# A decoder layer on eight cores: O tiles behind the convolution, the output projection inside the recurrence, and a new order of the first up blocks

### Which function is being tuned?

```python
h = rmsnorm(x, g_pre_mix) * (1 + sc1) + sh1
z = h @ w_in          # fox q, k, v, gate; mLSTM q, k, v, i, f, o
fox_o = fox_attention(...)                       # 8 heads of 64
mq_c, mk_c = split(silu(causal_dwconv([mq, mk], 4 taps)))
m_h = mlstm_chunkwise(mq_c, mk_c, mv, i_pre, f_pre)   # 4 heads of 128
mlstm_o = sigmoid(mo) * rmsnorm_per_head(m_h) * g_mlstm_head
mix = concat(fox_o, mlstm_o) @ w_out
x = x + gt1 * rmsnorm(mix, g_post_mix)
h = rmsnorm(x, g_pre_ffn) * (1 + sc2) + sh2
u = causal_dwconv(h @ w_up, 3 taps)
y = (silu(ua) * ub) @ w_down
x = x + gt2 * rmsnorm(y, g_post_ffn)             # x: 2048 x 1024 per core
```

### What was edited?

In each half the O tile of chunk i8 - 2 is made behind q/k chunk i8 (before: i8 - 1), and three O tiles stand behind the last q/k chunk. ScalarE's gate exponentials move up to i8 = 6 of the first half, and its last SiLU ahead of the last tanh and the V copies. GpSimd makes the first WK and CD ahead of the last three GP tiles, and each Ym waits for its own GP tile only. The barrier after the recurrence is gone: projection tiles 0 and 1 are issued ahead of the last two Ym transposes, with waits for the banks that they overwrite. The projection's banks become (0, 6, 4), the transposes back use banks 2 and 3, and the first two up chunks are issued block by block around the last two transposes. The banks of up and down are exchanged to fit.

```diff
@@ pool_m
                     for half in range(2):
+                        c0 = half * 8
                         for i in range(8):
-                            n = half * 8 + i
-                            if n + 4 < 16:
-                                pool_wm(n + 4)
-                            ... (the body of pool_gp, for each n)
+                            if c0 + i + 4 < 16:
+                                pool_wm(c0 + i + 4)
+                            if 2 <= i < 7:
+                                pool_gp(c0 + i - 2)
                         if half == 0:
                             pool.wait_ge(s_gca, 4)
                             pool.wait_ge(s_cinit, 8)
-                        else:
-                            pool.wait_ge(s_qk, 16)
-                            pool.wait_ge(s_gp, 16)
-                        c0 = half * 8
                         pool_wk(c0)
-                        pool_vw(c0)
                         pool_cd(c0)
                         pool_wk(c0 + 1)
+                        for i in range(5, 8):
+                            pool_gp(c0 + i)
+                        pool_vw(c0)
+                def pool_gp(t):
+                    sg = SIG[t % 2]
+                    if t == 0:
+                        pool.wait_ge(s_gmb, 16)
+                    pool.wait_ge(s_sig, t + 1)
+                    pool.tensor_scalar(sg, sg, 0.5, 0.5, ALU.mult, ALU.add).then_inc(s_sg, 1)
+                    pool.wait_ge(s_sg, t + 1)
+                    if t >= 8:
+                        pool.wait_ge(s_ym, 4 * (t - 7))
+                    pool.tensor_tensor(GP[:, (t % 8) * 512:(t % 8 + 1) * 512], sg, GMB[:], ALU.mult).then_inc(s_gp, 1)
@@ pe_m
-                            if i8 >= 1:
-                                pe_o(c0 + i8 - 1)
+                            if 2 <= i8 < 7:
+                                pe_o(c0 + i8 - 2)
...
-                        pe_o(c0 + 7)
+                        for i8 in range(5, 8):
+                            pe_o(c0 + i8)
...
-                        pe_yt(c0 + 6)
-                    pe_yt(15)
+                        if half == 0:
+                            pe_yt(6)
@@ act_m (act_gates holds the four exponentials, which stood behind the last SiLU)
                             if i8:
-                                act_tanh(c0 + i8 - 1)
                                 act_silu(c0 + i8 - 1)
+                            if 2 <= i8 < 7:
+                                act_tanh(c0 + i8 - 2)
+                            if half == 0 and i8 == 6:
+                                act_gates()
+                        act_tanh(c0 + 5)
+                        act_tanh(c0 + 6)
+                        act_silu(c0 + 7)
                         act_tanh(c0 + 7)
                         act_v(c0)
                         act_v(c0 + 1)
-                        act_silu(c0 + 7)
...
-                    act_ot(15)
@@ dve_y
-                    dve.wait_ge(s_gp, 8 * (c // 8 + 1))
+                    dve.wait_ge(s_gp, c + 1)
@@ end of the stage
-                end_stage()
@@ up
+            def up_base(w):
+                return 4 * (1 - w % 2)
+            def ups_done(w, blk):
+                if w < 2:
+                    return ((1, 2, 3, 7), (4, 5, 6, 8))[w][blk]
+                return 4 * w + blk + 1
@@ output projection
+                def mix_bank(t):
+                    return (0, 6, 4)[t % 3]
                 def sp_c():
+                    sp.wait_ge(s_ym, 64)
@@ pe_htrans
-                        ii = pe.matmul(PS[6 + t % 2]...
+                        ii = pe.matmul(PS[2 + t % 2]...
@@ pe_c
+                            if t == 1:
+                                pe.wait_ge(s_dn, 16)
+                            if t == 2:
+                                pe.wait_ge(s_sqm, 16)
+                                pe.wait_ge(s_ym, 64)
+                            pe.wait_ge(s_ot, t + 1)
...
                             ii.then_inc(s_ops, 1)
-                        if t >= 3:
+                            if t < 2:
+                                pe_yt(14 + t)
+                        if 3 <= t < 17:
                             pe_htrans(t - 3)
@@ act_c, in tile 0, behind its rstd
+                        if t == 0:
+                            act_ot(15)
@@ pe_u
+                    pe.wait_ge(s_wu[0], 16)
+                    pe.wait_ge(s_x1, 15)
+                    pe_up(0, 0)
+                    pe_up(0, 1)
+                    pe_up(0, 2)
+                    pe_htrans(14)
+                    pe.wait_ge(s_wu[1], 16)
+                    pe.wait_ge(s_x1, 16)
+                    pe_up(1, 0)
+                    pe_up(1, 1)
+                    pe.wait_ge(s_ht, 15)
+                    pe_up(1, 2)
+                    pe_htrans(15)
+                    pe.wait_ge(s_ht, 16)
+                    pe_up(0, 3)
+                    pe_up(1, 3)
+                    for w in range(2, 44):
...
```

More of the change, by code:

```diff
@@ L1047, in act_ot, with act_gates @@
                                    h4(PS[3].bitcast(BF16)[:, 0:512]), AF.Copy).then_inc(s_ot, 1)
+                def act_gates():
+                    act.wait_ge(s_gcd, 13)
+                    act.activation(GE[:, 0:64], GARG[:, 0:64], AF.Exp, bias=kcol[:, 1:2]).then_inc(s_gca, 1)
+                    act.activation(GE[:, 64:128], GARG[:, 64:128], AF.Exp).then_inc(s_gca, 1)
+                    act.activation(GE[:, 128:192], GARG[:, 128:192], AF.Exp, bias=kcol[:, 3:4], scale=2.0).then_inc(s_gca, 1)
+                    act.activation(GE[:, 192:252], GARG[:, 192:252], AF.Exp, bias=kcol[:, 1:2]).then_inc(s_gca, 1)
                 def act_m():
@@ L1221, in pool_wu @@
                 if w >= 4:
-                    pool.wait_ge(s_ups, 4 * (w - 3))
+                    pool.wait_ge(s_ups, ups_done(w - 4, 3))
                 pool.dma_start(out=W[w % 4], in_=d_wup[ch * 128:(ch + 1) * 128, :]).then_inc(s_wu[w % 4], 16)
@@ L1246, in build_nc, with mix @@
                 s_ht = sem("act_ht")
+                def mix_bank(t):
+                    return (0, 6, 4)[t % 3]
+                def mix(t):
+                    return PSALL[:, 512 * mix_bank(t): 512 * mix_bank(t) + 1024]
                 def tile_rows(d, t):
@@ L1278, in pe_htrans @@
                     for c in range(8):
-                        ii = pe.matmul(PS[6 + t % 2].bitcast(BF16)[:, c * 128:(c + 1) * 128], HB[t % 3][:, c * 128:(c + 1) * 128],
+                        ii = pe.matmul(PS[2 + t % 2].bitcast(BF16)[:, c * 128:(c + 1) * 128], HB[t % 3][:, c * 128:(c + 1) * 128],
                                        ident_b, is_transpose=True)
@@ L1291, in pe_c @@
                                 for hf in range(2):
-                                    ii = pe.matmul(PS[2 * (t % 3) + hf], OT[:, kc * 2048 + t * 128: kc * 2048 + (t + 1) * 128],
+                                    ii = pe.matmul(PS[mix_bank(t) + hf], OT[:, kc * 2048 + t * 128: kc * 2048 + (t + 1) * 128],
                                                    WO[:, kc * 1024 + hf * 512: kc * 1024 + (hf + 1) * 512],
@@ L1302, in act_c @@
                             act.wait_ge(s_ops, t + 1)
-                            act.activation(JK[:], PSALL[:, 1024 * (t % 3): 1024 * (t % 3 + 1)], AF.Square, scale=1.0 / 32,
+                            act.activation(JK[:], mix(t), AF.Square, scale=1.0 / 32,
                                            accum_out=SS[:, t:t + 1]).then_inc(s_sq1, 1)
@@ L1319, in act_c @@
                             act.activation(AP(BIGA, 16384, (t - 3) * 128, [[2048, 8], [1, 128]]),
-                                           PS[6 + (t - 3) % 2].bitcast(BF16), AF.Copy).then_inc(s_ht, 1)
+                                           PS[2 + (t - 3) % 2].bitcast(BF16), AF.Copy).then_inc(s_ht, 1)
                 def dve_c():
@@ L1327, in dve_c @@
                                 dve.wait_ge(s_bc, 64)
-                            mix = PSALL[:, 1024 * (t % 3): 1024 * (t % 3 + 1)]
-                            dve.scalar_tensor_tensor(mix, mix, SS[:, 32 + t: 33 + t], BC[0][:], ALU.mult, ALU.mult).then_inc(s_xm, 1)
+                            dve.scalar_tensor_tensor(mix(t), mix(t), SS[:, 32 + t: 33 + t], BC[0][:], ALU.mult, ALU.mult).then_inc(s_xm, 1)
                             if t >= 3:
@@ L1333, in dve_c @@
                             dve.wait_ge(s_xt[t % 4], 16 * (t // 4 + 1))
-                            dve.tensor_tensor(X1[t % 3][:], mix, XT[t % 4][:], ALU.add).then_inc(s_x1, 1)
+                            dve.tensor_tensor(X1[t % 3][:], mix(t), XT[t % 4][:], ALU.add).then_inc(s_x1, 1)
                         if t >= 1:
@@ L1379, in pe_u, with pe_up @@
                 def pe_u():
-                    for w in range(44):
+                    pe.wait_ge(s_wu[0], 16)
[15 more added lines that the diff above has]
+                    for w in range(2, 44):
                         pe.wait_ge(s_wu[w % 4], 16 * (w // 4 + 1))
                         for blk in range(4):
```

(17 more changed lines are left out.)

### Where does the old version spend its time?

One profiled execution on the slowest core, in us unless ns is written; L12 is line 12 of the kernel. 1 busy time (PEld: TensorE's weight loads), 2 busy tenths in 40 slices (PEclk: granted clock), 3 DMA queues, 4 the chain that ended last, 5 costly groups with the idle time before them and its releaser, 6 DMA issues.

```text
span 1022.9 us, 17602 instructions; the slowest of 8 cores (1018.0 to 1023.3 us)
## 1 busy us (share of the span) xinstructions
PE 912.2 (89%) x6070; PEld 468.7 (46%) x6070; DVE 562.5 (55%) x746; ACT 533.3 (52%) x865; POOL 296.8 (29%) x283
## 2 busy tenths in 40 slices
PE   0499999999989679876896999999999999999997
PEld 0144557777744444353443444444444444444443
DVE  6345631221147577685885677777777777222222
ACT  2276359999945455454896544545444454211111
POOL 5000012210024643480464345444444432100000
PEclk9699999999999889997997999999999999999999
DMA  9975029780015002052893354554323221232331
GB/s 186 204 158 134 2 39 137 113 144 3 2 32 135 12 2 41 1 84 83 243 253 123 52 83 74 82 83 69 47 40 42 33 40 62 79 127 102 105 124 62
DMA packets 36164, 87.85 MB, mean 86 GB/s; under 512 B 3696, under 2 KB 3984, under 8 KB 35824
## 3 DMA queue, kind: packets, MB, share of 16 engines
q0 software_dynamic: 21456, 41.59, 26.6%
q1 hardware_dynamic: 14624, 45.15, 13.5%
HBM read 111.12 MB, written 16.79 MB: 125 GB/s over the span
## 4 chain that ended last, share of the span: by engine, by line
PE 72%; ACT 6%; DVE 6%; issue 6%; DMA 4%; another core or an unknown queue 4%; POOL 1%; DVEq 0%; ACTq 0%; SPq 0%; POOLq 0%
PE ps L1389 30%; PE ps L1465 15%; PE ps L449 6%; PE ps L882 6%; PE ps L356 3%; PE ps L466 3%; PE ps L894 3%; PE ps L364 2%; DMA sb_VA<-wada 2%; DVE sb_Ym L1174 1%; ACT sb_jkC L1303 1%; ACT sb_jkC L1311 1%; PE ps L1292 1%; DMA sb_OT<-xT 1%
## 5 line engine op out<-in xcount | busy, mean ns | idle before, releaser
L1389 PE MATMUL ps<-sb_BIGA,sb_AR 128*128 128x512 bf16 x1408 | 305.8, 381 | 0.0
L1422 DVE SCALAR_TENSOR_TENSOR sb_AR<-ps,sb_smalls,sb_AR 128x1024 f32<-128x1024 f32 (+2 forms) x176 | 225.7, 1283 | 87.8 <-ACT sb_AR L1398 78.6
L1389 PEld LDWEIGHTS ps<-sb_BIGA,sb_AR 128*128 128x128 bf16 x1408 | 138.2, 98 | 167.2 <-issue 2.4
L1398 ACT ACTIVATE sb_AR<-ps,sb_smalls 128x1024 f32<-128x1024 f32 x88 | 106.0, 1205 | 158.9 <-PE ps L1389 158.9
L1465 PE MATMUL ps<-sb_wd,sb_G 128*128 128x512 bf16 x704 | 152.1, 379 | 0.0
L554 ACT ACTIVATE sb_ptf<-ps 128x512 bf16<-128x512 f32 (+1 forms) x288 | 135.1, 834 | 2.8 <-PE ps L449 1.9
L1376 POOL TENSOR_TENSOR sb_G<-sb_AR 128x2048 bf16<-128x2048 f32 x22 | 99.7, 4531 | 71.1 <-DVE sb_AR L1422 71.1
L1465 PEld LDWEIGHTS ps<-sb_wd,sb_G 128*128 128x128 bf16 x704 | 68.9, 98 | 83.1
L449 PE MATMUL ps<-sb_AR,sb_KZ 128*128 128x512 bf16 (+1 forms) x320 | 104.2, 345 | 1.3 <-ACT sb_VA L489 0.9
L466 PE MATMUL ps<-sb_VA,sb_ptf 128*128 128x65 bf16 x1088 | 79.4, 193 | 2.0 <-issue 1.6
L1501 DVE SCALAR_TENSOR_TENSOR sb_BIGA<-ps,sb_ssE,sb_BCE 128x1024 f32<-128x1024 f32 x16 | 20.5, 1283 | 109.8 <-ACT sb_ssE L1494 109.8
(11 more groups left out here) (177 smaller groups left out, 1105.6 us busy)
## 6 DMA issues: line engine op xcount, KB each, us to landing
sb_AR<-wup POOLq DMA_DIRECT2D x44, 256.0 KB, 3.9
sb_wa<-wada POOLq DMA_DIRECT2D x36, 256.0 KB, 4.9
sb_OT<-xT SPq DMA_DIRECT2D x4, 2048.0 KB, 16.6
sb_xtC<-x SPq DMA_DIRECT2D x16, 512.0 KB, 5.7
x1s<-sb_x1C SPq DMA_DIRECT2D x16, 512.0 KB, 6.7
sb_BIGA<-x1s SPq DMA_DIRECT2D x16, 512.0 KB, 4.0
out<-sb_BIGA SPq DMA_DIRECT2D x16, 512.0 KB, 2.9
sb_FW<-wfm POOLq DMA_DIRECT2D x24, 256.0 KB, 6.2
```

The lines of the kernel that those rows point to most:

```text
L1389: ii = pe.matmul(PS[4 * (w % 2) + blk], W[w % 4][:, kc * 128:(kc + 1) * 128], hblk(kc, blk), start=(kc == 0), stop=(kc == 7))
L1398: act.activation(ACC[w % 3][:, hf * 1024:(hf + 1) * 1024], PSALL[:, o + hf * 1024: o + (hf + 1) * 1024], AF.Identity, bias=smalls[:, C_FCB ...
L1422: dve.scalar_tensor_tensor(ACC[w % 3][:, lo:hi], PSALL[:, o + lo - sh: o + hi - sh], smalls[:, C_FCW + ch * 3 + tap: C_FCW + ch * 3 + tap ...
```

### How long did it take before?

| what | value |
|---|---|
| median time of 3 runs | 1026.75 us (1025.43 to 1026.8) |
| profiled execution, own time | 1026.1 us |
| its span, slowest core (core 4) | 1023.3 us |
| spans of the eight cores | 1018.0 to 1023.3 us |
| PE busy | 912.2 us (89%) |
| DVE busy | 562.5 us (55%) |
| ACT busy | 533.3 us (52%) |
| POOL busy | 296.8 us (29%) |
| PE share of the chain that ended last | 72% |

### Did it help?

Change in run time: -1.0%.

The kernel before took 1026.78 us and the changed kernel 1015.15 us (medians of four runs each), ratio 0.9898 with a 95% interval of 0.9875 to 0.9922. The forecast was 1013.2 us, range 1007.5 to 1018.5.

What follows compares the result with a forecast made beforehand. TensorE, the busiest engine, was taken as starved at three places around the change; 1.5 + 5 + 8 = 14.5 us, less 1 for unforeseen waits, gave 1026.75 - 13.5 = 1013.2 us, range 1007.5 to 1018.5.

Steps and rivals of the forecast that it cites:

- the 1 us held back for unforeseen waits: Whole kernel: 1 us taken off the 14.5 us sum of the gains, leaving 13.5 us.
- First recurrence: Before the first recurrence: gates' table load and WK move into the convolution, 1.5 us gained; nothing in the second half.
- Start of the projection: Recurrence to output projection: tile 0 follows at once, 5 us gained of 5.4 to 7.4, as the x tile must land.
- Tail: After the last projection tile: six up blocks, 10.4 us, fill TensorE's idle times; 8 us gained after 2 and 0.5 off.
- The shift kept to the end of the projection stage: Output projection: ScalarE paces the rest of the stage, so the 5 us won at its start last to its end.
- The way to the other side: Both convolutions stall 8 us each and late x tiles take back 5 us, giving 1029 us; chance of slower 0.02.

Runs made afterwards that it cites:

- second comparison: The changed kernel itself, nothing edited, run again against the kernel before on another chip: 1014.37 against 1026.49 us, ratio 0.988.
- with two blocks earlier: The changed kernel with the first two blocks of up chunk 0 issued ahead of the transpose of tile 13: ratio 0.9882 to the kernel before.

### Why was the prediction right on the sum and wrong on two of its terms?

**What made the kernel faster.** Most of it is the removed barrier between the recurrence and the output projection: with the barrier alone put back, the kernel was as fast as the one before (ratio 0.9992, 0.9979 to 1.0004; some of that is a lower clock on four cores of that chip), and the gap between the last Ym (VectorE's last output of the recurrence) and the first square (ScalarE's first work on a projection tile) was 8.2 us instead of 1.4 or 1.5. The new order of the first blocks of the up projection (eight matmuls each) gives 3.2 to 4.4 us. The O tiles behind the convolution give at most 1.8, and perhaps nothing: with their order put back the ratio was 0.9893, the changed kernel's. On the four cores whose up stage ran at the full clock the three parts, each put back alone, cost 7.1, 3.2 and 0.3 us, together 10.6 of the 10.9 us by which the change shortened those cores. The changed kernel of this account ran on another chip than those three, each against the kernel before on its own, so a us either way (an estimate) is open.

**Mechanism and bound.** The prediction took TensorE as starved at three places around the change, and forecast 1026.75 - 13.5 = 1013.2 us. Measured were 1015.15 and, in a second comparison, 1014.37 us. The three places were right; two sizes were not. The sum is near by luck: the tail lacked about 4 us, and the start of the projection (0.9 us more than its term), the first half (0.7 to 1.2 us more) and the 1 us held back for unforeseen waits made up for a good part of it.

**First recurrence, 1.5 us, second half nothing: the mechanism right, the size open.** The forecast had the gates' exponentials and WK leave the wait in front of the first recurrence. WK did: it ended 3.3 us before the last tap on core 4. From its first q/k chunk on, the first half of the mLSTM stage went from 92.2 to 89.9 and 89.4 us in the two traces of the changed kernel, the second stayed at 94.6. But with the order of the O tiles and gates alone put back, those four cores lost 0.3 us only, so 1.5 us is neither shown nor refuted. The parts were larger than the sum told: the two recurrences became 3.9 and 1.8 us shorter, and the convolutions ahead of them 1.2 to 1.6 and 1.7 us longer. That TensorE starts the third q/k chunk with a wait of 2.13 us (before: 0.40), since no O tile fills it now, was not in the prediction.

**Start of the projection, 5 us: too small.** The forecast let the first projection tile follow the recurrence at once, and cut the 5.4 to 7.4 us of that to 5 because the x tile is requested only after the last Ym. The gap shrank by 5.9 us, and by 6.7 against the kernel with the barrier put back. The x tile did hold up some cores, behind the first square: on six of eight cores of the first trace the first addition followed its scaling by 0.17 us, but on cores 1 and 3 it waited 1.95 and 0.78 us for the tile, and core 1 needed 66.4 us for its projection stage. Core 1, VectorE's timeline:

```profile
476.73 1.22 DVE L1366 TENSOR_TENSOR sb_x1C<-ps,sb_xtC 128x1024 f32<-128x1024 f32 x1 [1.95 <-DMA sb_xtC<-x]
```

No core waited for it in the kernel before or with the barrier put back.

**Tail (from the projection's last square to the end), 8 us: the step that failed.** The prediction put six up blocks of 1.73 us, 10.4 us of work, into the time from the last projection tile to the old first block, and took 2.5 off. That was read from what could be moved, not from when it may start. TensorE runs its queue in order, and the first block stands behind the transpose of tile 13, whose input GpSimd delivers about 4 us after the last square. The up projection so started 5.1 us after the last square instead of 13.0 (4.8 us as the mean of the first trace, where one core started at 2.2), and the window was 7.9 us. Of these some 3.7 were given back before the down projection: 0.9 for two transposes that used to run in idle time, 2.2 in waits of 1.26, 0.26 and 0.69 us behind the late last transpose, and the rest in tenths. The down projection took 0.3 us more. The tail went from 478.4 to 474.2 and 474.6 us, 3.8 to 4.2 instead of 8. Both halves of this were tried. With the last transpose issued two blocks earlier the waits shrank to 0.77 us and the tail on four cores to 472.3; with two blocks ahead of the transpose of tile 13 the tail fell to 471.2 on three cores, about the 3.3 us expected of it, and to about 472.9 on the others. Neither moved the time of the whole kernel measurably.

**The shift kept to the end of the projection stage: nearly.** The forecast had ScalarE pace this stage, so that what is won at its start lasts. It took 63.6 us before and 63.9 after in the second trace. In the first trace three cores needed 65.4 to 69.4 us: core 1 by its x tile, the other two by waits like this one. Core 4, VectorE's timeline:

```profile
531.59 1.22 DVE L1366 TENSOR_TENSOR sb_x1C<-ps,sb_xtC 128x1024 f32<-128x1024 f32 x1 [2.47 <-DMA x1s<-sb_x1C]
```

A store of x1 had not finished. The kernel before shows such waits too, of 0.53 and 0.89 us on cores 6 and 7, but they did not lengthen its stage. In the six traces of kernels without the barrier 13 of 48 cores needed more than 65 us for the stage, in the two with it none of 16 (63.6 to 64.1 us). So the earlier start probably costs some cores a part of what it gains; the way by which it does was not tried.

**The way to the other side**, both convolutions stalled by 8 us each, did not come: in the changed kernel they lengthened by 1.8 us at most. The late x tiles, its other half, came on two cores of eight, with 0.78 and 1.95 us instead of 5.

### What carries over to other kernels?

To size what fills an idle time of an in-order engine, take the window from the instant at which the first filler may be issued, behind the last instruction that still stands ahead of it, and count the instructions that used to be hidden in the gap. Whatever is put in front of a producer in the same queue (here the last transpose behind three blocks) delays its consumers; look for the new wait there first. A barrier costs more than its own wait (0.98 us of the 7.4 here): it stops the tile that could have filled the wait for the last result, and here the next one started at the low clock (granted 0.50 for its first 4.4 us on core 4 of the kernel with the barrier put back).

### What did the runs show of the hardware?

- The same wait costs differently from core to core. In the changed kernel's first half every core waits 2.13 us at the third q/k chunk; core 2 then made the chunk in 3.61 us and core 6 in 5.30 us, and between the first q/k chunk and the first score matmul they needed 50.2 us at granted clock 1.00 and 54.5 us at 0.92. From 296 to 302 us the granted clock of core 6 was 0.76, from 297 to 303 us that of core 2 was 1.00. TensorE's timelines, core 2 and then core 6:

```profile
293.99 3.61 PE L884 MATMUL ps<-sb_BIGA,sb_FW 128*128 128x512 bf16 x16 [2.13 <-DVE sb_WOR L1108]
```

```profile
295.32 5.30 PE L884 MATMUL ps<-sb_BIGA,sb_FW 128*128 128x512 bf16 x16 [2.13 <-DVE sb_WOR L1108]
```

  Core 6 had also begun the stage at the low level, 0.50 of 2.4 GHz. The Trainium skill, page "TensorE: Matmul & The Clock Gate", section "Part 1: The HAM clock gate", says that the array's clock is gated to half by how busy it has been; these rows agree.
- On one of the two chips, all four cores of one die had a mean granted clock of 0.95 to 0.99 in a long stretch of the up stage (565 to 700 us), where TensorE was busy almost without a gap. In the kernel with the last transpose earlier it was 0.95 on cores 0 and 1 and 0.99 on cores 2 and 3, in spells of a few us at 0.81 (580.2 to 586.7 us on core 0); cores 4 to 7 had 1.00. The tails were 480.4 us at 0.95, 474.9 and 475.4 at 0.99, and 470.9 to 473.3 at 1.00. In the changed kernel and with two blocks earlier all eight cores showed 1.00 there. The Trainium skill, page "TensorE: Matmul & The Clock Gate", section "Seeing it yourself", names a peak-current limit that takes a whole die to 13/16 of the clock (0.81) once three of its cores run dense matmuls, and holds it while the load lasts. The level agrees with the 0.81 here; that it is held does not, as the spells were short, and eight cores at 1.00 went through the same stage without one.
